# Two mixers of a hybrid decoder step: GLA's front work placed in other slots of a block, S5's parts worked on two and one ahead

### What does this kernel compute?

```python
def _trunk(x, gla_h0, s5_h0_re, s5_h0_im, prm):
    for i in range(DEPTH):
        h = _rmsnorm(x, prm['g_pre_mix'][i])
        if i % N_MIXERS == 0:
            m, st = _gla_mixer(h, gla_h0[j], ...)      # q, k, v, r, gl = split(h @ w_in)
                                                       # gk = log_sigmoid(gl @ w_gate_up + b) / 16
                                                       # S_t = diag(exp(gk_t)) S_{t-1} + k_t^T v_t ; o_t = q_t S_t
                                                       # m = (rmsnorm(o) * silu(r)) @ w_out
        else:
            m, sr, si = _s5_mixer(h, ...)              # u = h @ w_in, 64 groups of 16 channels
                                                       # h_t = lam * h_{t-1} + B u_t (complex, 64 states a group)
                                                       # y = Re(C h) + d * u
                                                       # m = (gelu(y) @ w_a) * sigmoid(gelu(y) @ w_b)
        x = x + _rmsnorm(m, prm['g_post_mix'][i])
        h = _rmsnorm(x, prm['g_pre_mlp'][i])
        f = jnp.square(jax.nn.relu(h @ prm['w_up'][i])) @ prm['w_down'][i]
        x = x + _rmsnorm(f, prm['g_post_mlp'][i])
```

### What does the change do?

In GLA the q and k projections of the next block are spread evenly over a block's four slots (two a slot), the front of block b+2 (gl and gates) moves from slot 3 to slot 2, and its scans to slot 3, two of the four ahead of the state and two behind the outputs' gating; those of block 1 go ahead of the loop. The next block's chunk references come at the head of slot 0. The first norm waits for two constants instead of five, and the second x tile is loaded behind them. In S5 the first lag kernel is formed during the input projection and sent out there. The samples' transposes are made once for all 64 groups, into their own tile Uall, and the samples' states get matmuls and a bank of their own. In a pass of the core's loop TensorE does both halves of the states of part j+1, the transposes XT and UT of part j+2, then the outputs of part j and K of part j+2; U is copied in halves. SyncE loads the table and X ahead of the turn of K, of which it does part j+1 in a pass instead of part j+2.

```diff
--- before.py
+++ after.py
@@ -125,8 +125,8 @@
     if b < 3:
-        out += gla_qk(b + 1)[{0: slice(0, 0), 1: slice(0, 3), 2: slice(3, 6), 3: slice(6, 8)}[i]]
-    if i == 3 and b < 2:
+        out += gla_qk(b + 1)[2 * i:2 * i + 2]
+    if i == 2 and b < 2:
         gl, *gates = gla_front(b + 2)
...
@@ -338,14 +338,14 @@
     load_x(0)
-    load_x(1)
     sp.dma_start(out=m.ident[:], in_=T["ident_bf"]).then_inc(s.const_in, 16)
     sp.dma_start(out=m.gpre[:], in_=bc_rows(T["g_pre_mix"][0:1, :])).then_inc(s.const_in, 16)
-    sp.dma_start(out=m.nbg[:, :], in_=T["gla_b_gate"].rearrange("o (h p) -> p (o h)", p=128), allow_slow_non_contiguous=True).then_inc(s.const_in, 16)
+    load_x(1)
+    sp.dma_start(out=m.nbg[:, :], in_=T["gla_b_gate"].rearrange("o (h p) -> p (o h)", p=128), allow_slow_non_contiguous=True).then_inc(s.gate_in, 16)
     load_x(2)
     load_x(3)
-    sp.dma_start(out=m.m01s, in_=T["m01s"]).then_inc(s.const_in, 16)
-    sp.dma_start(out=m.m01[:, :], in_=T["m01p"][:, 0:512]).then_inc(s.const_in, 16)
+    sp.dma_start(out=m.m01s, in_=T["m01s"]).then_inc(s.gate_in, 16)
+    sp.dma_start(out=m.m01[:, :], in_=T["m01p"][:, 0:512]).then_inc(s.gate_in, 16)
     load_x(4)
...
@@ -697,18 +697,18 @@
         act.copy(out=m.kinT[t % 2][:, :, :], in_=m.tb[:, 0:H, :]).then_inc(s.kinT, 1)
+        if t % 4 == 0 and t // 4 < 3:
+            decays(t // 4 + 1)
         if t + 1 < TILES:
...
             o_copy(t - 1)
-        if t % 4 == 3 and t // 4 < 2:
+        if t % 4 == 2 and t // 4 < 2:
             gl_copy(t // 4 + 2)
...
             prenorm(t + 11)
-        if t % 4 == 0 and t // 4 < 3:
-            decays(t // 4 + 1)
-        if t % 4 == 3 and t // 4 < 2:
+        if t % 4 == 2 and t // 4 < 2:
             front(t // 4 + 2)
...
@@ -813,12 +813,14 @@
     dve.memset(m.lc[:, :, 0:1], 0.0).then_inc(s.setup, 1)
-    dve.wait_ge(s.const_in, 16 * 5)
-    dve.tensor_scalar(out=m.nbg[:, :], in0=m.nbg[:, :], scalar1=-1.0, scalar2=None, op0=ALU.mult).then_inc(s.setup, 1)
+    dve.wait_ge(s.const_in, 16 * 2)
     prenorm(0)
...
         hT_copy(p - 1)
+        if p == 2:
+            dve.wait_ge(s.gate_in, 16 * 3)
+            dve.tensor_scalar(out=m.nbg[:, :], in0=m.nbg[:, :], scalar1=-1.0, scalar2=None, op0=ALU.mult).then_inc(s.setup, 1)
 
...
@@ -856,31 +858,38 @@
     v_copy(0)
+    for h in range(H):
+        scan(1, h)
     prenorm(10)
...
             postnorm(t - 2)
+        if t % 4 == 0 and t // 4 < 3:
+            chunk_refs(t // 4 + 1)
+            for p in range(2):
+                d_ref(t // 4 + 1, p)
         if t + 1 < TILES:
...
         dve.tensor_tensor(out=m.att[t % 2], in0=m.pa[:, :, :], in1=m.maskT[:, :].rearrange("p (o t) -> p o t", o=1).broadcast_to([128, H, 128]), op=ALU.mult).then_inc(s.att, 1)
-        if t % 4 == 0 and t // 4 < 3:
-            nb = t // 4 + 1
-            for h in range(H):
-                scan(nb, h)
+        scans = t % 4 == 3 and t // 4 < 2
+        if scans:
+            for h in range(2):
+                scan(t // 4 + 2, h)
         state(t)
...
         gate_out(t)
-        if t % 4 == 0 and t // 4 < 3:
-            chunk_refs(nb)
-            for p in range(2):
-                d_ref(nb, p)
+        if scans:
+            for h in range(2, H):
+                scan(t // 4 + 2, h)
+        if t + 10 <= TILES and t % 4 == 2:
+            hT_copy(t + 10)
         for use in gla_slot_front(t):
...
                 qk(use)
-        if t + 10 <= TILES:
+        if t + 10 <= TILES and t % 4 != 2:
             hT_copy(t + 10)
...
@@ -1606,10 +1615,9 @@
 
-    order = [("x", p) for p in range(17)] + [("XT", 0, 0), ("XT", 0, 1)]
+    order = [("x", p) for p in range(17)] + [("US",)]
     for j in range(PARTS):
-        order += [("UT", j, 0), ("UT", j, 1), ("US", j)]
-        order += [("XT", j + 1, 0), ("XT", j + 1, 1)] if j + 1 < PARTS else []
+        order += [("XT", j, 0), ("XT", j, 1), ("UT", j, 0), ("UT", j, 1)]
     order += [("Z", 0), ("Z", 1)]
...
@@ -1737,22 +1746,24 @@
             load_W2(2)
+        if p == 14:
+            turn_K(0)
     sp.wait_ge(s.hn, 17)
     sp.dma_start(out=m.gain[:], in_=bc_rows(T["g_post_mix"][1:2, :])).then_inc(s.gpost_in, 16)
-    turn_K(0)
     for j in range(-1, PARTS - 1):
 
-        if j + 2 < PARTS:
-            turn_K(j + 2)
+        if j >= 0 and j + 2 < PARTS:
+            sp.wait_ge(s.g, 4 * (j + 1))
+            load_tab(j + 2)
         if 2 <= j + 3 < PARTS:
...
             load_X(j + 3)
+        if 1 <= j + 1:
+            turn_K(j + 1)
         if 0 <= j and j + 3 < PARTS:
...
             load_W2(j + 3)
-        if j >= 0 and j + 2 < PARTS:
-            sp.wait_ge(s.g, 4 * (j + 1))
-            load_tab(j + 2)
+
 
...
@@ -1847,29 +1858,43 @@
             ins.then_inc(s.psT, 1)
-        if j == 0:
-            pe.wait_ge(s.Us, 1)
-        b = take(("US", j))
-        for g in range(8):
-            ins = pe.transpose(out=b[0:64, g, 0:16], in_=m.Ug[:, 8 * j + g, :, :].rearrange("p r c -> p (r c)"), identity=m.ident[0:16, 0:16])
+
+    def us_trans():
+        pe.wait_ge(s.Us, 3)
+        b = take(("US",))
+        for g in range(NG):
+            ins = pe.transpose(out=b[0:64, g // 8, g % 8 * 16:g % 8 * 16 + 16], in_=m.Ug[:, g, :, :].rearrange("p r c -> p (r c)"), identity=m.ident[0:16, 0:16])
         ins.then_inc(s.psT, 1)
...
         k = 2 * j + h
-        pe.wait_ge(s.U, 3 * j + 3)
-        pe.wait_ge(s.W3, 2 * j + 2)
-        if k >= 1:
-            pe.wait_ge(s.rot, 4 * (k - 1) + 2)
-            pe.wait_ge(s.Vs, k)
-        else:
-            pe.wait_ge(s.zero, 6)
+        pe.wait_ge(s.U, 4 * j + 2 * h + 2)
+        pe.wait_ge(s.W3, 2 * j + h + 1)
+        if j >= 1:
+            pe.wait_ge(s.rot, 4 * (k - 2) + 2)
         for b in range(2):
...
             for g2 in range(2):
-                o = slice(g2 * 64, g2 * 64 + 64)
+                o, g = slice(g2 * 64, g2 * 64 + 64), 2 * pr + g2
                 for ri in range(2):
-                    pe.matmul(m.big[o, b, 144 * ri:144 * ri + 144], lhsT=m.W3[j % 2][:, pr, 0, ri, o], rhs=m.U[j % 2][:, 2 * pr + g2, 128:272], start=True, stop=False)
-                    ins = pe.matmul(m.big[o, b, 144 * ri + 16:144 * ri + 144], lhsT=m.W3[j % 2][:, pr, 1, ri, o], rhs=m.U[j % 2][:, 2 * pr + g2, 0:128], start=False, stop=True)
+                    c0 = 256 * b + 128 * ri
+                    pe.matmul(m.big[o, h, c0:c0 + 128], lhsT=m.W3[j % 2][:, pr, 0, ri, o], rhs=m.U[j % 2][:, g, 128:256], start=True, stop=False)
+                    ins = pe.matmul(m.big[o, h, c0:c0 + 128], lhsT=m.W3[j % 2][:, pr, 1, ri, o], rhs=m.U[j % 2][:, g, 0:128], start=False, stop=True)
+        ins.then_inc(s.V, 1)
+
+    def sample_states(j):
+        if j >= 1:
+            pe.wait_ge(s.Vs, j)
+        else:
+            pe.wait_ge(s.Uall, 1)
+            pe.wait_ge(s.zero, 5)
+        if j >= 2:
+            pe.wait_ge(s.zs, 2 * (j - 1))
+        for g in range(8):
+            o, pr = slice(g % 2 * 64, g % 2 * 64 + 64), g // 2
+            for ri in range(2):
+                c0 = 256 + 32 * pr + 16 * ri
+                ins = pe.matmul(m.big[o, 5, c0:c0 + 16], lhsT=m.W3[j % 2][:, pr, 0, ri, o], rhs=m.Uall[:, 8 * j + g, :], start=True, stop=True)
         ins.then_inc(s.V, 1)
...
@@ -1885,16 +1910,17 @@
                 pe.matmul(m.big[:, bank, r0:r0 + 256], lhsT=U[:, g, 0:128], rhs=D_[:, g, :], start=True, stop=False)
-                pe.matmul(m.big[:, bank, r0 + 128:r0 + 256], lhsT=U[:, g, 144:272], rhs=D_[:, g, 0:128], start=False, stop=False)
+                pe.matmul(m.big[:, bank, r0 + 128:r0 + 256], lhsT=U[:, g, 128:256], rhs=D_[:, g, 0:128], start=False, stop=False)
                 pe.matmul(m.big[:, bank, r0:r0 + 256], lhsT=Hin[rows, pr, 0, :], rhs=W2[rows, 0, pr, :], start=False, stop=False)
...
             pe.wait_ge(s.zs, 2 * j)
+        pe.wait_ge(s.Vs, min(j + 2, PARTS))
         for g in range(8):
...
             rows, out = slice(64 * g2, 64 * g2 + 64), m.big[32 + 32 * g2:48 + 32 * g2, 5, r0:r0 + 64]
-            pe.matmul(out, lhsT=U[:, g, 128:144], rhs=D_[:, g, 64:128], start=True, stop=False)
+            pe.matmul(out, lhsT=m.Uall[:, 8 * j + g, :], rhs=D_[:, g, 64:128], start=True, stop=False)
             pe.matmul(out, lhsT=m.h0b[rows, 4 * j + pr, 0, :], rhs=W2[rows, 0, pr, 0:64], start=False, stop=False)
...
@@ -1944,22 +1970,24 @@
         in_proj(p)
+        if p == 9:
+            kernel_K(0)
+    us_trans()
     w3_trans(0)
-    kernel_K(0)
+    u_trans(0)
     for j in range(-1, PARTS):
...
         if j + 1 < PARTS:
-            u_trans(j + 1)
             states(j + 1, 0)
+            states(j + 1, 1)
+            sample_states(j + 1)
+        if j + 2 < PARTS:
+            w3_trans(j + 2)
+            u_trans(j + 2)
         if j >= 0:
-            if j == 0:
-                pe.wait_ge(s.h0b, 2)
             outputs(j)
         if j + 2 < PARTS:
-            w3_trans(j + 2)
             kernel_K(j + 2)
-        if j + 1 < PARTS:
-            states(j + 1, 1)
```

(45 more changed lines are left out.)

### What did one profiled run look like?

How to read it: one execution, slowest core, us unless ns; L and a number is a source line. 1 busy time by engine, 2 the same in 40 slices (tenths; PEclk the granted TensorE clock), 3 DMA queues, 4 the chain that set the end, 5 groups by cost and what they waited for, 6 DMA issues and landing times.

```text
span 2016.3 us, 28565 instructions; the slowest of 8 cores (2002.2 to 2016.3 us)
## 1 busy us (share of the span) xinstructions
PE 1661.9 (82%) x9344; PEld 826.5 (41%) x9344; DVE 870.0 (43%) x1182; ACT 777.9 (39%) x1531; POOL 747.0 (37%) x689
## 2 busy tenths in 40 slices
PE   1679797982579989999982857778999999999997
PEld 1334343441335434444441433334444444455443
DVE  2455545442410667553451544454553044332235
ACT  1353545442455313443541522222435622333353
POOL 1155545652328777666431011224553000000034
PEclk9799898986689999999995975657999999999998
DMA  9543222336443342333456563334362222222145
GB/s 189 105 120 125 85 96 84 116 105 162 130 85 55 72 85 68 78 76 68 129 180 142 189 109 102 95 88 88 130 161 94 42 42 31 33 42 42 22 147 167
DMA packets 102828, 200.68 MB, mean 100 GB/s; under 512 B 9936, under 2 KB 54112, under 8 KB 102688
## 3 DMA queue, kind: packets, MB, share of 16 engines
q1 hardware_dynamic: 67744, 146.25, 23.0%
q0 software_dynamic: 33712, 48.29, 16.3%
q10 hardware_dynamic: 1232, 4.33, 0.6%
HBM read 189.58 MB, written 57.54 MB: 123 GB/s over the span
## 4 chain that ended last, share of the span: by engine, by line
PE 69%; DVE 10%; DMA 6%; ACT 6%; issue 5%; POOL 1%; SPq 1%; POOLq 0%; ACTq 0%; DVEq 0%
PE psd_m L1455 23%; PE psu_m L1435 20%; PE ring_g L447 6%; PE ring_g L436 3%; PE big_s L1937 3%; PE ring_g L513 3%; PE big_s L1819 2%; DMA win_s<-s_w_in 1%; DMA m_g<-m01p 1%; DMA xt_m<-xa_p 1%; PE big_s L1887 1%; PE big_s L1889 1%; DVE hn_m L2189 1%; DMA tab_dr<-qar_m 1%; DMA D_s<-kp_dr 1%
## 5 line engine op out<-in xcount | busy, mean ns | idle before, releaser
L1455 PE MATMUL psd_m<-wd_m,aT_m 128*128 128x512 bf16 (+1 forms) x2176 | 477.8, 381 | 13.2 <-DVE facc_m L1557 9.1
L1435 PE MATMUL psu_m<-hT_m,wu_m 128*128 128x424 bf16 (+4 forms) x2560 | 475.8, 348 | 15.1 <-ACT ar_m L1493 14.9
L1557 DVE TENSOR_TENSOR facc_m<-psd_m,facc_m 128x1024 f32<-128x1024 f32 (+1 forms) x204 | 249.4, 1224 | 502.0 <-PE psd_m L1455 502.0
L1493 ACT ACTIVATE ar_m<-psu_m 128x424 bf16<-128x424 f32 (+4 forms) x320 | 166.1, 521 | 485.0 <-PE psu_m L1435 482.1
L1435 PEld LDWEIGHTS psu_m<-hT_m,wu_m 128*128 128x128 bf16 x2560 | 251.6, 100 | 236.6 <-issue 36.2
L1455 PEld LDWEIGHTS psd_m<-wd_m,aT_m 128*128 128x128 bf16 (+1 forms) x2176 | 212.0, 99 | 274.2 <-issue 55.4
L1484 ACT ACTIVATE aT_m<-ar_m 128x424 bf16<-128x424 bf16 (+4 forms) x320 | 168.1, 546 | 1.5 <-ACT qar_m L1256 1.5
L1601 POOL TENSOR_TENSOR facc_m<-facc_m,xt_m 128x1024 f32<-128x1024 f32 (+1 forms) x34 | 79.9, 2351 | 148.3 <-DVE facc_m L1547 148.3
L447 PE MATMUL ring_g<-win_g,hT_g 128*128 128x512 bf16 x512 | 123.0, 396 | 9.3 <-DVE ntmp_g L799 9.2
L1567 POOL DMA_DIRECT2D wu_m<-w_up x32 | 24.8, 777 | 228.6 <-PE psu_m L1435 186.5
L1570 POOL DMA_DIRECT2D wd_m<-w_down x16 | 12.3, 769 | 231.4 <-PE psd_m L1455 198.3
(11 more groups left out here) (327 smaller groups left out, 2369.2 us busy)
## 6 DMA issues: line engine op xcount, KB each, us to landing
wu_m<-w_up POOLq DMA_DIRECT2D x32, 512.0 KB, 9.5
xt_m<-xa_p SPq DMA_DIRECT2D x32, 512.0 KB, 6.2
wd_m<-w_down POOLq DMA_DIRECT2D x16, 1024.0 KB, 10.9
xr_g<-xp SPq DMA_DIRECT2D x18, 512.0 KB, 3.7
S_g<-sg SPq DMA_DIRECT2D x16, 512.0 KB, 4.0
glas<-S_g SPq DMA_DIRECT2D x16, 512.0 KB, 3.0
xa_p<-xr_g SPq DMA_DIRECT2D x16, 512.0 KB, 2.6
xb_p<-facc_m SPq DMA_DIRECT2D x16, 512.0 KB, 4.2
```

What stands on the lines that cost most here:

```text
L1435: ins = pe.matmul(m.psu[k % 2][:, 0:n], lhsT=m.wu[w % 2][:, kc, f % 4 * 128:(f % 4 + 1) * 128], rhs=m.hT[:, kc, t0:t0 + n], start=(kc == 0 ...
L1455: ins = pe.matmul(m.psd[kd % 2][0:n, half * 512:(half + 1) * 512], lhsT=a_rows(m, b, bi, f, i), rhs=m.wd[(b + f // 4) % 2][:, f % 4, half ...
L1493: act.activation(out=m.ar[k % 2][:, 0:n], in_=m.psu[k % 2][:, 0:n], func=AF.Relu).then_inc(s.relu, 1)
L1557: dve.tensor_tensor(out=m.facc[0:n, i, :], in0=m.psd[kd % 2][0:n, :], in1=m.facc[0:n, i, :], op=ALU.add).then_inc(s.f, 1)
```

### What were the times without the change?

| | before |
|---|---|
| median of 3 runs | 2018.52 us (2016.27 to 2103.86) |
| the profiled execution | 2017.8 us |
| its span on the slowest core | 2016.3 us |
| spans of the 8 cores | 2002.2 to 2016.3 us |
| TensorE, VectorE, ScalarE, GpSimd busy | 82%, 43%, 39%, 37% |

### What happened to the run time?

Change in run time: -3.5%.

The kernel takes 1947.93 us with the change (median of 5 runs) and 2026.32 us before (median of 5). In some executions of either kernel the cores of one die run at a lower clock and take longer; the ratios leave these out, the medians do not. The ratio is 0.965, 95% interval 0.961 to 0.969: 3.5% faster, some 71 us of the 2018.5 from which the forecast started. The forecast was 1933 us, 85 us less; its range held the result. Its terms did not come out as they were given.

What follows compares the result with a forecast made beforehand. The prediction took TensorE to stay the bound of S5's parts and summed 54 + 12 + 18 + 5 = 89 us, less some 4 us: 2018.5 - 85 = 1933 us, 8 times in 10 between 1895 and 1972.

Steps and rivals of the forecast that it cites:

- Where TensorE waits: S5 core: TensorE stands still 6.47 us a part before the sample transposes, for VectorE's copy of U.
- What removes it: S5 core: making U copies and transposes two parts ahead saves 7.7 us in each of 7 parts, 54 us.
- The table load: S5 core, rival: K's turn behind it holds parts at 24 us; with stalled scans, 2021 us; within 2% had 0.07.
- What bounds a part afterwards: S5 core: TensorE stays the bound near 16.5 us a part, VectorE having 12.29 us of work; 54 us saved.
- a term that the forecast had as an extra: S5 core: if fuller use lifts TensorE's clock, the gain is more than 54 us; no size given.
- The start of the core: S5: D of part 0 made during the projections lets outputs begin near 1188; 12 of 20 us counted.
- 18 us at the block starts: GLA: scans ahead of the state leave TensorE partly idle; three such places give back some 6 us each.
- 5 us at the beginning: GLA's start: first norm no longer waits for m01p, 25.71 us; weights still fill DMA engines, so 5 us.
- The total: Whole kernel: 89 us of gains less some 4 us of other waits, from 2018.5 to 1933 us.

### Why the prediction held, and which of its steps did not

The main cause of the measured 3.5% is a loop between engines in S5's core, which the change cuts. Before, TensorE formed the second half of the next part's states only behind the outputs of the current part and the next lag kernel. On VectorE the second rotation stood behind two things, that second half and the lag-0 addition to the next lag kernel, which needs ScalarE's copy of it. The copy of U stood behind that rotation, and TensorE could not go on without the copy. A part cost 24.2 us although no engine had more than 17 us of work. The timelines of TensorE and VectorE in the kernel before (core 6):

```profile
1246.99 0.23 PE L1872 MATMUL big_s<-U_s,W_s 128*64 128x128 bf16 x2
```
```profile
1247.29 0.19 DVE L2091 TENSOR_TENSOR Kp_s<-big_s,dI_s 128x32 bf16<-128x32 f32 x1 [6.19 <-ACT Kp_s L2012]
1247.40 0.69 DVE L2114 TENSOR_TENSOR ra_s<-big_s,tab_s 128x512 f32<-128x512 f32 x1
...
1253.87 1.27 DVE L2099 COPY U_s<-psT_s 128x1024 bf16<-128x1024 bf16 x2
```

The second half was there at 1247.22 us and the lag-0 addition could start at 1247.29, so one of the two moved alone should have given next to nothing; the change moves both. That the half is needed was shown: with it put back behind the outputs, and all else as changed, the core (from the last matmul of the input projection to the first of the gated one) went from 132.4 to 192.6 us, of 209.5 before, and the kernel to 0.994 of the time before. The lag-0 addition was not put back alone.

Of the 70 us that the change takes out of the stretch from the first to the last output matmul, half are TensorE's waits and half its work, at a higher clock (medians of the eight cores; us, granted clock):

```
                                             stretch  TensorE busy  idle  clock
before                                         170.2         121.7  48.4   0.58
before, with the half and the lag-0 addition
moved and the table load in front              139.2         123.3  15.9   0.55
with the change                                100.0          87.3  12.4   0.80
```

- **Where TensorE waits** (the forecast named the wait for the copy of U, 6.47 us a part). The wait was the right one, and it is gone.
- **What removes it** (the forecast: that copies and transposes are made two parts ahead). This step failed. With U's transposes and copies back at one part ahead the core was 138.6 us, 6 more; with both kinds of transposes behind the outputs 137.3 us, 5 more. What frees the copy is that both halves of the states run ahead of the outputs and the lag-0 addition no longer waits for a K of the same pass, so that VectorE has its input early.
- **The table load.** The forecast took SyncE's new order as the danger. It is a condition of the gain instead. The kernel before with the half moved, the lag-0 addition behind the rotations and SyncE's order left as it was took 238.9 us in the core, some 31 us a part, because the table stood behind the turn of K; with the table load in front the core took 178.4 us.
- **What bounds a part afterwards** (the forecast: TensorE, near 16.5 us, 54 us in all). This step failed in the kernel's favour. From the first to the last output matmul the core lost 70 us instead of 54. The idle time that went is 36 us, less than the forecast's 54; the other 34 are TensorE's own work, which takes less at the higher clock, a term that the forecast had as an extra and gave no size. In one part at 0.91 this work took 12.51 us where it had taken 16.94 at 0.57, and VectorE, 12.99 of 13.40 us busy, set the pace. 1.6 us a part more of VectorE copies made the stretch 8.0 us longer, in part because the clock was lower too (0.71), 16 more transposes a part on TensorE only 0.8 us. On two cores the clock stood at 0.50 in the last part of the same kernel, and that part took 17.8 us from its first states to the next, with TensorE busy 16.55 of 17.00 us: there TensorE is the bound, as the forecast had it.
- **The start of the core** (12 us). It was 7.0: the first output matmul came 26.5 us behind the projections instead of 33.5.
- **GLA** (18 us at the block starts, 5 us at the beginning). The beginning gave 8 us, more than the 5. The new slots cost 10 us: in the six profiled kernels that have them, first to last output projection took 316.6 to 316.9 us (medians of the cores); in those with the old ones it took 303.9 to 307.0, but for one profile with 321.9, where core 5 was granted 0.86 of the clock up to 480 us instead of 0.89. The table below shows where: the block starts gave 3 us and not 18, slot 3 gave 10, and slot 2 took 20. It grew in the two blocks in which it received the front of the block after next, and not in the third, which has none. The forecast read a half-empty window as time to be had, and didn't ask what would stand in the slots that received the work. None of the moved pieces was put back alone.
- **The total** came out near by luck, because the errors offset: S5 gave 77 us where 66 were forecast, and GLA 2 us less than nothing where 23 were.

GLA's slots, from TensorE's attention of one tile to that of the next (core 0, us; three blocks one after the other):

```
                           before                with the change
slots 0 and 1 together     41.8  48.0  46.6      40.0  47.8  45.7
slot 2                     20.5  20.5  19.4      31.3  30.9  18.3
slot 3                     27.0  24.7  18.4      20.6  20.6  18.4
```

Of the 70 us between the first and the last output, three moves on the kernel before gave 31 us, all of it idle time of TensorE. The other 39 are less sure, and 36 of them are TensorE's work at the higher clock. Why the clock rose stays open. The kernel with the three moves had little more idle time than the change, but in each part one stop of 1.7 us, for a bank that both halves shared, and shorter ones around the samples' transposes; in a steady part after the change no stop was longer than 0.9 us. That these stops kept the clock down fits both traces, but no run took them away alone, and on two cores after the change the clock fell to 0.50 without such a stop.

The Trainium skill, page "TensorE: Matmul & The Clock Gate", section "HAM oscillation — how this bites in real kernels", describes a loop in which each pass's wait sends the clock back to its lower level, and advises to order the loop so that TensorE stays busy. The traces here agree in direction: 0.58 with a stop of some 6 us in each part, 0.80 with the change.

### What carries over to other kernels?

When two engines hand work to each other every pass, follow the chain once round through every engine and queue before pricing a move: the wait that the profile names (a copy) may stand behind others that set it (half of a matmul group and a small addition, ready within 0.1 us of each other, so that moving one alone should do little), and a load queued behind a waiting transfer closes the loop as well as a matmul does. A stretch in which the clock is low can be worth more than its waits, since its work shrinks too if the clock rises: here 36 us of waits and 34 us of work. It need not rise: with 32 of the 48 us of idle time gone it was still 0.55. Price both cases, and the engine that comes next. Spreading work over slots moves the stall: price the slots that receive it.

### What did the runs show of the hardware?

A few small VectorE instructions cost several times their own time when a GpSimd instruction on SBUF runs beside them. The timelines of both engines in one part after the change (core 2):

```profile
1235.94 1.22 DVE L2168 TENSOR_TENSOR Hfin_s<-gA_s,gB_s 128x2 f32<-128x2 f32 x1
...
1239.15 0.15 DVE L2168 TENSOR_TENSOR Hfin_s<-gA_s,gB_s 128x2 f32<-128x2 f32 x1
```
```profile
1235.70 1.44 POOL L2284 TENSOR_TENSOR gB_s<-hp_s,tab_s 128x512 f32<-128x512 f32 x1
```

The same instruction on two columns takes 1.22 us while GpSimd multiplies and 0.15 us when it does not; the long one ends at 1237.16 us, GpSimd's at 1237.14. In this part two more such instructions take 1.34 and 1.48 us against 0.42 and 0.41, some 3 us of 13.4 in all, on the engine that now bounds the part. VectorE's multiplies of the rotation, with one input in PSUM, are not slowed: 0.68 us beside GpSimd, 0.67 to 0.69 without. The Trainium skill, page "SBUF — State Buffer", section "Who interferes with whom", states that a VectorE instruction with two SBUF inputs contends with a GpSimd instruction that reads SBUF; these rows agree.
